# Five dense feed-forwards: the output banks are opened by the first step's second product instead of by four products of zeros, and the first two steps stand ahead of the loop

## The chip, the core and the metric

One core of a Trainium2 chip runs the whole program in one launch. TensorE (PE) multiplies, and writes eight banks of PSUM of 128 x 512 float32 each. VectorE (DVE), ScalarE (ACT) and GpSimd (POOL) work beside it, and SyncE (SP) issues the loads of the weights. Each engine works through its own queue of instructions in order, and the queues meet only at semaphores. The metric is the device time of one execution in microseconds (us); a version's time is the median of its runs. Two versions are told apart here from about 0.2% on.

## What is computed

Two transformer blocks, then two more of another kind (DEPTH is 2 for each), over 256 tokens of width 1024 in float32. The part that the change touches is the dense feed-forward, a SwiGLU of width 2816. It runs five times: in the first block (with a gate), and twice in each of the two last blocks (halved).

```python
def swiglu(x, w_gate, w_up, w_down):
    return (jax.nn.silu(x @ w_gate) * (x @ w_up)) @ w_down
...
    f = swiglu(h, ffn_w_gate[l // 2], ffn_w_up[l // 2], ffn_w_down[l // 2])
    x = x + g2[:, None] * f
...
for l in range(DEPTH):
    x = x + 0.5 * swiglu_2(rmsnorm(x, ffn1_norm[l]), ffn1_w_gu[l], ffn1_w_down[l])
    ...
    x = x + mix
    x = x + 0.5 * swiglu_2(rmsnorm(x, ffn2_norm[l]), ffn2_w_gu[l], ffn2_w_down[l])
return x
```

## The kernel before, in words

**Precision.** Every float32 operand is split into a high and a low float32r part, and `passes` (L387) makes one product of three: high by high, low by high, high by low. Its matmuls all carry line L390. The three have a `start` flag on the first one, which overwrites the bank instead of adding to it, where `first` is true.

**Weights.** SP loads the weights in units of 128 x 1024 into twelve buffers `raw`. `split_one` (L358) makes a unit ready: ACT copies it to `hi` (L367), then DVE subtracts to get `lo` (L369). There are six buffers of each, so a unit can be split once PE has released the unit six before it (`unit_free`).

**A feed-forward** (`ffn_steps`, L700) goes over the 2816 hidden columns in eleven steps of 256. A step's first product (`pe_gate_up`) takes four units, gate and up side by side, for token tile 0 into bank 0 and for tile 1 into bank 1: 24 matmuls of 512 columns each. ACT makes `silu_g` (L564), DVE multiplies by the up half (`hid`, L572 or L574). Then PE turns `hid` into bank 2 with four transposes (`pe_turn`, L585), ACT and DVE split that into `hidT` (L593, L595), and the second product (`pe_down`, L598: two units, 24 matmuls) adds the step's share into banks 4 to 7, which hold the output of both token tiles through all eleven steps.

**The pipeline.** Step n's queue on PE is: first product for tile 0 of step n; transposes of step n-1; first product for tile 1 of step n; second product of step n-1. DVE's queue in that step is: `hid` of tile 1 of step n-1, two units of `lo`, `hidT_lo`, `hid` of tile 0 of step n, four units of `lo`.

**The head.** Ahead of the steps stands step 0's first product, which takes in the normalised tokens as they come. After it `zero_y` (L688) opens banks 4 to 7: four matmuls of a 1 x 128 by a 1 x 512 bfloat16 tile of zeros, with `start` set, so that every `pe_down` may add. On ACT and DVE the queue there reads: `silu_g` and `hid` of tile 0, the four units of step 1 (`split_to`, L738), late additions of the stage before (`run_late`), and whatever `behind` brings: `odd_tables` in the feed-forward that stands ahead of the last mixer, which is seventeen small operations on `tables_sb` and a memset on DVE, and `even_tables` in the first of the four `ffn_2`.

**The loop.** Steps 1 and 2 to 9 and 10 go in pairs (`round_of`). In the four calls from `ffn_2` the first four pairs are trips of a loop with a branch on PE, ACT and DVE (L746), and the last pair stands behind it in straight code. In block 1's feed-forward, which also sums conditioning weights (`aside`), the first pair already stands ahead of the loop, and the loop has three trips. SP has a loop of its own.

**Names below.** The five places where `zero_y` stood are called places 1 to 5, at 198, 1339, 1638, 1827 and 2153 us of the span. Place 1 is block 1's; place 4 is the one with `odd_tables`.

Of the kernel before, what the change touches and what calls it, by code (L numbers as in the profile page):

```python
# [40 lines left out]
SLAB = 512  # L41
RAW, SPL = 12, 6
UNITS_GU, UNITS_D = 4, 2
# [61 lines left out]
def program(nc, io, out):  # L105

    sp, act, pe, dve = nc.sync, nc.scalar, nc.tensor, nc.vector
    SP, ACT, PE, DVE = (Engine(nc, q, n) for q, n in
                        ((sp, "sp_count"), (act, "act_count"), (pe, "pe_count"), (dve, "dve_count")))
# [97 lines left out]
    col_at, n = {}, 0  # L207
# [4 lines left out]
    row_at, n = {}, 0  # L212
# [3 lines left out]
    tab_at, n = {}, 0  # L216
# [43 lines left out]
    def split_end(u):  # L260

        return raw_of(u) + 1
# [116 lines left out]
    def split_to(n):  # L379
        while st["split"] < min(n, total):  # L380
            split_one()
# [5 lines left out]
    def passes(bank, left, right, first, last):  # L387

        for n, (a, b) in enumerate(((0, 0), (0, 1), (1, 0))):
            ins = pe.matmul(bank, left[a], right[b], start=first and n == 0, stop=last and n == 2)  # L390
        return ins
# [7 lines left out]
    bank_mark = [()] * 8  # L399
# [136 lines left out]
    def pe_gate_up(t, u, g, lap, turned=None):  # L536
        if g > 0:
            pe.wait_ge(ffn["ev"].hid, 2 * (g - 1) + t + 1 + 4 * lap)
        for j in range(UNITS_GU):
            if t == 0:  # L540
                pe.wait_ge(lo_done, split_end(u + j) + 12 * lap)
            w = unit(u + j)
            for kk in range(2):
                k = 2 * j + kk
                if turned:
                    PE.need(turned["marks"][t][k])
                ins = passes(psum[t][:, :], [a[:, k, t * P:(t + 1) * P] for a in aT],
                             [r[:, kk, :] for r in w], k == 0, k == KD - 1)
            if t == 1:
                ins.then_inc(unit_free, 1)  # L550
            elif j == UNITS_GU - 1:
                ins.then_inc(ffn["ev"].gu, 1)
            if t == 0 and turned and j == turned.get("at", 1):
                turn_second(turned)

    def silu_mul(t, u_end, g, lap, weight, scale=None):

        if t == 0:
            act.wait_ge(ffn["ev"].gu, g + 1 + 2 * lap)
        else:  # L560
            act.wait_ge(unit_free, u_end + 12 * lap)
        if g > 0:
            act.wait_ge(ffn["ev"].hid, 2 * (g - 1) + t + 1 + 4 * lap)
        act.activation(silu_g[:, t, :], psum[t][:, 0:STEP_F], ACTF.Silu,  # L564
                       scale=scale(t) if scale else 1.0).then_inc(ffn["ev"].silu, 1)
        dve.wait_ge(ffn["ev"].silu, 2 * g + t + 1 + 4 * lap)
        if g > 0:
            dve.wait_ge(ffn["ev"].turned, g + 2 * lap)
        up = psum[t][:, STEP_F:2 * STEP_F]
        weight = weight or scale  # L570
        if weight is None:
            ins = dve.tensor_tensor(hid[:, t, :], silu_g[:, t, :], up, ALU.mult)  # L572
        else:
            ins = dve.scalar_tensor_tensor(out=hid[:, t, :], in0=silu_g[:, t, :], scalar=weight(t),  # L574
                                           in1=up, op0=ALU.mult, op1=ALU.mult)
        ins.then_inc(ffn["ev"].hid, 1)

    def pe_turn(g, lap):

        pe.wait_ge(ffn["ev"].hid, 2 * g + 2 + 4 * lap)  # L580
        if g > 0:
            pe.wait_ge(ffn["ev"].lo, g + 2 * lap)
        for f in range(2):
            for t in range(NT):
                ins = pe.transpose(psum[2][:, f * S + t * P:f * S + (t + 1) * P],  # L585
                                   hid[:, t, f * P:(f + 1) * P], ident)
        ins.then_inc(ffn["ev"].turned, 1)

    def hidT_split(u_before, g, lap):

        act.wait_ge(ffn["ev"].turned, g + 1 + 2 * lap)
        act.wait_ge(unit_free, u_before + 12 * lap)
        act.activation(hidT[0][:, :], psum[2][:, :], ACTF.Copy).then_inc(ffn["ev"].hi, 1)  # L593
        dve.wait_ge(ffn["ev"].hi, g + 1 + 2 * lap)
        dve.tensor_tensor(hidT[1][:, :], psum[2][:, :], hidT[0][:, :].bitcast(F32),  # L595
                          ALU.subtract).then_inc(ffn["ev"].lo, 1)

    def pe_down(u, g, lap):  # L598

        pe.wait_ge(ffn["ev"].lo, g + 1 + 2 * lap)  # L600
        for f in range(2):
            pe.wait_ge(lo_done, split_end(u + f) + 12 * lap)
            w = [s[(u + f) % SPL] for s in (hi, lo)]
            for t in range(NT):
                for half in range(2):
                    ins = passes(psum[4 + 2 * t + half][:, :],
                                 [a[:, f * S + t * P:f * S + (t + 1) * P] for a in hidT],
                                 [r[:, half * SLAB:(half + 1) * SLAB] for r in w], False, False)
            ins.then_inc(unit_free, 1)

    def pe_down_tile(u, t, last):
# [70 lines left out]
    def look_ahead(n):  # L682

        for _ in range(n):
            if st["split"] < total:
                split_one()

    def zero_y(banks=range(4, 8)):  # L688

        for b in banks:  # L690
            PE.need(*bank_mark[b])
            pe.matmul(psum[b][:, :], zeros[:, 0:P], zeros[:, :], start=True, stop=False)
# [7 lines left out]
    def ffn_steps(turned=None, weight=None, scale=None, final=False, aside=None, dense=False, behind=lambda: None):  # L700

        begin, end = aside or (lambda *n: None, lambda *n: None)
        g0, u0, lap = ffn["g"], st["use"], st["lap"]
        rounds = (STEPS - 1) // 2
        head = 1 if aside else 0
        looped = rounds - 1 - head

        def step(g, u, lap, n, i, last=False):  # L710
            pe_gate_up(0, u, g, lap)
            silu_mul(1, u, g - 1, lap, weight, scale)
            look_ahead(UNITS_D)
            pe_turn(g - 1, lap)
            hidT_split(u, g - 1, lap)
            end(n - 1, i)
            begin(n, i, 0)
            pe_gate_up(1, u, g, lap)
            silu_mul(0, None, g, lap, weight, scale)
            look_ahead(UNITS_GU)  # L720
            if not last:
                pe_down(u + UNITS_GU, g - 1, lap)
                begin(n, i, 1)

        def round_of(g, u, lap, i, n=1, last=False):
            for b in range(2):
                step(g + b, u + b * (UNITS_GU + UNITS_D), lap, n + b, 2 * i, last and b == 1)


        pe_gate_up(0, u0, g0, lap, turned)  # L730
        if scale:
            ACT.need(turned["r"])
            DVE.need(turned["r"])
        silu_mul(0, None, g0, lap, weight, scale)
        pe_gate_up(1, u0, g0, lap, turned)
        if dense:
            zero_y()
        split_to(u0 + UNITS_GU + UNITS_GU)  # L738
        run_late()
        behind()  # L740
        g, u = g0 + 1, u0 + UNITS_GU
        if aside:
            round_of(g, u, lap, 0)
            g, u = g + 2, u + RAW
        split = st["split"]
        with nc.Fori(0, looped, engines=compute) as i:  # L746
            st["lap"] = lap + i
            round_of(g, u, lap + i, i, 1 + 2 * head)
        st["lap"], st["split"] = lap, split + RAW * looped
        g, u = g + 2 * looped, u + RAW * looped  # L750
        round_of(g, u, lap, 0, STEPS - 2, True)
        g, u = g + 2, u + RAW - UNITS_D

        silu_mul(1, u, g - 1, lap, weight, scale)

        def at_end():
            look_ahead(UNITS_D)
        marks = pe_downs_last(u, g - 1, at_end)
        ffn["g"], st["use"] = g, u + 2 * UNITS_D
        return marks  # L760
# [45 lines left out]
    m = PE.did(pe.transpose(psum[3][:, 0:c_at + KD], vec_rows[0:c_at + KD, :], ident[0:c_at + KD, 0:c_at + KD]))  # L806
    c_mark = ACT.run([m], act.activation, c_cols[:, :], psum[3][:, c_at:c_at + KD], ACTF.Silu)
    m = DVE.run([c_mark], dve.tensor_copy, cols[:, 0:n_cols], psum[3][:, 0:n_cols])
# [16 lines left out]
    def run_late(n=9):  # L825


        while late and n:
            late.pop(0)()
            n -= 1  # L830
# [1808 lines left out]
    def experts_on_all_tokens():  # L2639
# [55 lines left out]
        hidT_split(u, g - 1, 0)  # L2695
        look_ahead(UNITS_D)
        pe_down(u, g - 1, 0)
        st["use"] = u0 + NE * FFN_UNITS
        assert st["split"] == split - 2 + NE * FFN_UNITS
# [369 lines left out]
```

## Time and profile before

| what | value |
|---|---|
| three runs, median | 2332.11 us (2331.55 to 2333.23) |
| the profiled execution, its own time | 2333.91 us |
| its span in the profile | 2332.3 us |
| granted TensorE clock, mean | 0.987 |
| PE busy | 2248.4 us, 96% of the span |
| DVE busy | 1709.7 us, 73% |
| ACT busy | 1396.8 us, 60% |
| POOL busy | 27.8 us, 1% |

Each engine's busy time is a share of one span, so the engines overlap. The granted clock is that of TensorE alone: 1.00 is 2.4 GHz, 0.50 is 1.2 GHz. The profiled execution lies 1.80 us over the median and 0.68 us over the longest of the three runs. Its span is 1.6 us shorter than its time.

### The profile page before, as it was taken

Reading aid. Unit: us, or ns where it says so; the run is one execution under the profiler, and the core shown is the slowest. Engines: PE = TensorE matmul, PEld = TensorE weight load, DVE = VectorE, ACT = ScalarE, POOL = GpSimd, SP = SyncE. Lnnn points to the kernel's source line nnn. Section 1 sums busy time; section 2 is a strip of 40 time slices with the busy share of each in tenths; the row PEclk is TensorE's granted clock in tenths of the full one; section 3 lists DMA queues with packets and bytes.
Section 4 is the critical chain, followed back from the end, with each engine's and each line's share of the span. In section 5 each row is a group of like instructions: output and inputs, shape, how many; then the busy total and the mean of one; then the engine's idle time right before and its main releaser. Section 6 shows DMA issues by size and latency. Waiting matters only on the chain.

```text
span 2332.3 us, 34496 instructions
## 1 busy us (share of the span) xinstructions
PE 2248.4 (96%) x10532; PEld 1856.5 (80%) x10532; DVE 1709.7 (73%) x2245; ACT 1396.8 (60%) x2046; POOL 27.8 (1%) x56
## 2 busy tenths in 40 slices
PE   7999999999999999999999999999999999879999
PEld 6877887787888888888887788877888888767887
DVE  6877777868989999999999855576555655754554
ACT  4545445557787787787777744475544544665443
POOL 0000110000000000000000000000000000000000
PEclk9999999998999999999999999999999999989999
DMA  9776885848999999999999865543656555412661
GB/s 383 268 225 208 307 290 203 284 137 241 363 353 366 350 350 367 351 366 354 353 359 354 280 206 184 187 158 121 199 180 192 170 184 175 155 51 77 203 197 54
DMA packets 403943, 571.54 MB, mean 245 GB/s; under 512 B 27868, under 2 KB 324376, under 8 KB 403832
## 3 DMA queue, kind: packets, MB, share of 16 engines
q1 hardware_dynamic: 394360, 543.28, 69.5%
q0 software_dynamic: 6304, 22.62, 3.1%
q10 hardware_dynamic: 3168, 4.25, 0.5%
q8 instruction: 60, 0.98, 0.2%
q14 instruction: 51, 0.42, 0.1%
HBM read 568.99 MB, written 1.05 MB: 244 GB/s over the span
## 4 chain that ended last, share of the span: by engine, by line
PE 84%; DVE 9%; ACT 4%; issue 2%; DMA 0%; SPq 0%; DVEq 0%; ACTq 0%
PE bank L390 76%; DVE lo L369 3%; DVE acc_sum L312 1%; PE bank L585 1%; ACT hi L367 1%; PE bank L2747 1%; ACT xn L102 1%; DVE aT_lo L102 1%; PE bank L1912 1%; PE bank L2874 1%; DVE small L102 1%; PE bank L2816 0%; ACT aT_hi L102 0%; PE bank L350 0%; DVE x_res L102 0%
## 5 line engine op out<-in xcount | busy, mean ns | idle before, releaser
L369 DVE TENSOR_TENSOR lo<-raw,hi 128x1024 fp32r<-128x1024 f32 x981 | 1158.5, 1221 | 173.6 <-ACT hi L367 156.6
L367 ACT ACTIVATE hi<-raw 128x1024 fp32r<-128x1024 f32 x981 | 987.3, 1054 | 92.5 <-PE bank L390 91.8
L390 PE MATMUL bank<-hi,aT_hi 128*128 128x512 f32 (+1 forms) x2016 | 811.5, 403 | 14.4 <-DVE aT_lo L102 9.2
L390 PE MATMUL bank<-hi,aT_lo 128*128 128x512 f32 (+1 forms) x2016 | 789.3, 392 | 0.0
L390 PE MATMUL bank<-lo,aT_hi 128*128 128x512 f32 (+1 forms) x2016 | 787.8, 391 | 0.0
L390 PEld LDWEIGHTS bank<-hi,aT_hi 128*128 128x128 f32 x2016 | 381.7, 189 | 97.3 <-issue 9.6
L390 PEld LDWEIGHTS bank<-hi,aT_lo 128*128 128x128 f32 x2016 | 381.3, 189 | 81.4
L390 PEld LDWEIGHTS bank<-lo,aT_hi 128*128 128x128 f32 x2016 | 382.4, 190 | 74.4 <-issue 1.9
L390 PE MATMUL bank<-hi,hidT_hi 128*128 128x512 f32 x792 | 309.7, 391 | 0.9 <-DVE hidT_lo L2755 0.9
L390 PE MATMUL bank<-hi,hidT_lo 128*128 128x512 f32 x792 | 308.3, 389 | 0.0
L390 PE MATMUL bank<-lo,hidT_hi 128*128 128x512 f32 x792 | 308.3, 389 | 0.0
L390 PEld LDWEIGHTS bank<-hi,hidT_hi 128*128 128x128 f32 x792 | 148.7, 188 | 31.4 <-DVE hidT_lo L2755 1.2
L390 PEld LDWEIGHTS bank<-hi,hidT_lo 128*128 128x128 f32 x792 | 148.7, 188 | 31.2
L390 PEld LDWEIGHTS bank<-lo,hidT_hi 128*128 128x128 f32 x792 | 148.7, 188 | 30.3
L574 DVE SCALAR_TENSOR_TENSOR hid<-silu_g,r_keep,bank 128x256 f32<-128x256 f32 x88 | 41.8, 475 | 140.2 <-ACT silu_g L564 139.7
L564 ACT ACTIVATE silu_g<-bank,r_keep 128x256 f32<-128x256 f32 x88 | 41.5, 471 | 161.3 <-PE bank L390 161.2
L593 ACT ACTIVATE hidT_hi<-bank 128x512 fp32r<-128x512 f32 x50 | 29.9, 598 | 175.5 <-PE bank L585 175.5
L595 DVE TENSOR_TENSOR hidT_lo<-bank,hidT_hi 128x512 fp32r<-128x512 f32 x50 | 34.6, 691 | 126.6 <-ACT hidT_hi L593 126.6
L2735 ACT ACTIVATE silu_g<-bank 128x256 f32<-128x256 f32 x88 | 33.9, 385 | 112.8 <-PE bank L390 112.8
L312 DVE SCALAR_TENSOR_TENSOR acc_sum<-raw,c_cols,acc_sum 128x512 f32<-128x512 f32 x92 | 68.9, 749 | 3.8 <-DMA raw<-ada_units 1.3
L2753 ACT ACTIVATE hidT_hi<-bank 128x256 fp32r<-128x256 f32 x88 | 34.0, 386 | 52.7 <-PE bank L2747 52.7
L1069 DVE SCALAR_TENSOR_TENSOR acc_sum<-ada_slot,c_cols,acc_sum 128x512 f32<-128x512 f32 x70 | 52.6, 751 | 2.6
(322 smaller groups left out, 1526.5 us busy)
## 6 DMA issues: line engine op xcount, KB each, us to landing
raw<-moe_w_gate SPq DMA_DIRECT2D x352, 256.0 KB
raw<-moe_w_up SPq DMA_DIRECT2D x352, 256.0 KB
raw<-moe_w_down SPq DMA_DIRECT2D x176, 512.0 KB
raw<-ffn_w_gu SPq DMA_DIRECT2D x352, 256.0 KB
raw<-ffn_w_down SPq DMA_DIRECT2D x110, 512.0 KB
raw<-ada_units SPq DMA_DIRECT2D x56, 512.0 KB
raw<-w_in SPq DMA_DIRECT2D x56, 512.0 KB
ada_slot<-ada_units POOLq DMA_DIRECT2D x40, 512.0 KB, 5.0
```

The lines of the kernel that those rows point to most:

```text
L102: return self.did(op(*args, **kw))
L312: ins = dve.scalar_tensor_tensor(out=acc[:, :], in0=src, scalar=c, in1=acc[:, :], op0=ALU.mult, op1=ALU.add)
L367: act.activation(hi[u % SPL][:, :], raw[r % RAW][:, :], ACTF.Copy).then_inc(hi_done, 1)
L369: dve.tensor_tensor(lo[u % SPL][:, :], raw[r % RAW][:, :], hi[u % SPL][:, :].bitcast(F32), ALU.subtract).then_inc(lo_done, 1)
L390: ins = pe.matmul(bank, left[a], right[b], start=first and n == 0, stop=last and n == 2)
L564: act.activation(silu_g[:, t, :], psum[t][:, 0:STEP_F], ACTF.Silu, scale=scale(t) if scale else 1.0).then_inc(ffn["ev"].silu, 1)
L574: ins = dve.scalar_tensor_tensor(out=hid[:, t, :], in0=silu_g[:, t, :], scalar=weight(t), in1=up, op0=ALU.mult, op1=ALU.mult)
L593: act.activation(hidT[0][:, :], psum[2][:, :], ACTF.Copy).then_inc(ffn["ev"].hi, 1)
L595: dve.tensor_tensor(hidT[1][:, :], psum[2][:, :], hidT[0][:, :].bitcast(F32), ALU.subtract).then_inc(ffn["ev"].lo, 1)
L1069: ins = dve.scalar_tensor_tensor(out=acc[:, :], in0=src, scalar=c, in1=acc[:, :], op0=ALU.mult, op1=ALU.add)
L2735: act.activation(silu_g[:, g % 2, :], psum[g % 2][:, 0:STEP_F], ACTF.Silu).then_inc(ev.silu, 1)
L2753: act.activation(hidT[0][:, 0:S], psum[2][:, 0:S], ACTF.Copy).then_inc(ev.hi, 1)
```

## The change

`zero_y` is no longer called in the dense feed-forwards (its definition stays, for another routine). `pe_down` has an argument `first`, true in step 1 alone: it waits for the last readers of banks 4 to 7, and its first unit's matmuls set `start`, so that they overwrite. As step 1 now differs from the other steps, it can't be in the loop's body: `head` is 1 for all five, so the four calls from `ffn_2` have steps 1 and 2 in straight code, and their loops make three trips instead of four. Block 1's feed-forward had that shape already.

```diff
-    def pe_down(u, g, lap):
-
+    def pe_down(u, g, lap, first=False):
+
+        if first:
+            PE.need(*(m for b in range(4, 8) for m in bank_mark[b]))
         pe.wait_ge(ffn["ev"].lo, g + 1 + 2 * lap)
...
-                                 [r[:, half * SLAB:(half + 1) * SLAB] for r in w], False, False)
+                                 [r[:, half * SLAB:(half + 1) * SLAB] for r in w], first and f == 0, False)
...
-        head = 1 if aside else 0
+        head = 1
...
             if not last:
-                pe_down(u + UNITS_GU, g - 1, lap)
+                pe_down(u + UNITS_GU, g - 1, lap, n == 1)
...
         pe_gate_up(1, u0, g0, lap, turned)
-        if dense:
-            zero_y()
         split_to(u0 + UNITS_GU + UNITS_GU)
         run_late()
         behind()
         g, u = g0 + 1, u0 + UNITS_GU
-        if aside:
-            round_of(g, u, lap, 0)
-            g, u = g + 2, u + RAW
+        round_of(g, u, lap, 0)
+        g, u = g + 2, u + RAW
```

PE's queue at place 5 before, from the last matmuls of step 0 for tile 1 to the first of step 1 for tile 0 (`hi` and `lo` with their buffer numbers, the semaphores waited for in brackets, `ISA` and `REGISTER_ALU` are the loop's register work):

```order
L390 MATMUL bank1<-lo0,aT_hi 128x512
L390 MATMUL bank1<-hi0,aT_lo 128x512
L692 MATMUL bank4<-zeros 128x512
L692 MATMUL bank5<-zeros 128x512
L692 MATMUL bank6<-zeros 128x512
L692 MATMUL bank7<-zeros 128x512
L746 UNCONDITIONAL_BRANCH
L538 ISA
L541 ISA [waits dense_hid]
L390 MATMUL bank0<-hi1,aT_hi 128x512 [waits lo_done]
```

The same place in the changed kernel:

```order
L390 MATMUL bank1<-lo0,aT_hi 128x512
L390 MATMUL bank1<-hi0,aT_lo 128x512
L390 MATMUL bank0<-hi1,aT_hi 128x512 [waits lo_done,dense_hid]
L390 MATMUL bank0<-lo1,aT_hi 128x512
L390 MATMUL bank0<-hi1,aT_lo 128x512
```

The zeros, the branch and the register work are gone; step 1's first matmul waits for the same two things, `hid` of tile 0 and the unit in buffer 1, right behind step 0's last. The branch now stands behind step 2:

```order
L390 MATMUL bank7<-lo0,hidT_hi_54 128x512
L390 MATMUL bank7<-hi0,hidT_lo_55 128x512
L745 UNCONDITIONAL_BRANCH
L538 ISA
L541 ISA [waits dense_hid]
L390 MATMUL bank0<-hi1,aT_hi 128x512 [waits lo_done]
```

So the loop is entered between a second product and a first product, where its back branch also lands. DVE's queue at place 4 before, from `hid` of tile 0 of step 0 to `hidT_lo`:

```order
L574 SCALAR_TENSOR_TENSOR hid_53<-silu_g_52,r_keep,bank0 128x256 [waits dense_turned,dense_silu,dve_count]
L369 TENSOR_TENSOR lo2<-raw10,hi2 128x1024 [waits hi_done]
...
L102 TENSOR_TENSOR tables_sb<-tables_sb,rows 128x64 x8
L102 TENSOR_TENSOR tables_sb<-tables_sb,rows 128x32 x8
L102 TENSOR_TENSOR tables_sb<-rows 128x64
L102 MEMSET tables_sb 128x32
L746 UNCONDITIONAL_BRANCH
L566 ISA
L568 ISA [waits dense_silu]
L574 SCALAR_TENSOR_TENSOR hid_53<-silu_g_52,r_keep,bank1 128x256 [waits dense_turned]
L368 ISA
```

In the changed kernel the branch and the three `ISA` are gone from between these, and nothing else is moved: the units, the tables, and then `hid` of tile 1, for which step 1's transposes wait.

## Rows read from the trace of the kernel before

**Rows 1.** The page: busy time by engine; the chain that ended last, by engine.

```profile
PE 2248.4 (96%) x10532; PEld 1856.5 (80%) x10532; DVE 1709.7 (73%) x2245; ACT 1396.8 (60%) x2046; POOL 27.8 (1%) x56
...
PE 84%; DVE 9%; ACT 4%; issue 2%; DMA 0%; SPq 0%; DVEq 0%; ACTq 0%
```

**Rows 2.** Line L692, the zeros: duration in ns, first and last start.

```profile
L692 PE MATMUL bank<-zeros x20: 374/374/385, 197.6 to 2153.6; 1*128 1x512 bf16 x20
```

**Rows 3.** The chain that ended last: start us, us, what; places 1 and 3.

```profile
197.63 0.96 PE bank L692 x4
198.59 5.68 PE bank L390 x24
...
1637.91 0.96 PE bank L692 x4
1638.88 5.68 PE bank L390 x24
1644.56 0.44 PE bank L585 x4
1645.00 16.37 PE bank L390 x72
```

**Rows 4.** The same chain: steps 1, 2 and 9 behind place 2.

```profile
1349.06 16.37 PE bank L390 x72
1365.43 0.44 PE bank L585 x4
1365.87 16.36 PE bank L390 x72
...
1483.48 16.37 PE bank L390 x72
```

**Rows 5.** DVE in order of time, places 1, 3, 4 and 5: start, us, [idle before].

```profile
194.96 4.63 DVE L369 TENSOR_TENSOR lo<-raw,hi 128x1024 fp32r<-128x1024 f32 x4 [0.53 <-ACT hi L367]
...
1635.62 4.63 DVE L369 TENSOR_TENSOR lo<-raw,hi 128x1024 fp32r<-128x1024 f32 x4 [0.41 <-ACT hi L367]
1640.17 0.47 DVE L574 SCALAR_TENSOR_TENSOR hid<-silu_g,r_keep,bank 128x256 f32<-128x256 f32 x1
...
1830.41 1.98 DVE L102 TENSOR_TENSOR tables_sb<-tables_sb,rows 128x64 f32<-128x64 f32 x16
...
1832.49 0.44 DVE L574 SCALAR_TENSOR_TENSOR hid<-silu_g,r_keep,bank 128x256 f32<-128x256 f32 x1
...
2152.00 4.63 DVE L369 TENSOR_TENSOR lo<-raw,hi 128x1024 fp32r<-128x1024 f32 x4 [0.41 <-ACT hi L367]
2156.55 0.47 DVE L574 SCALAR_TENSOR_TENSOR hid<-silu_g,r_keep,bank 128x256 f32<-128x256 f32 x1
```

**Rows 6.** PE in order of time, places 4 and 5.

```profile
1833.34 0.60 PE L585 MATMUL bank<-tables_sb,hid 128*128 128x128 f32 x4
...
2152.61 0.39 PE L390 MATMUL bank<-hi,aT_lo 128*128 128x512 f32 x1
2152.93 1.03 PE L692 MATMUL bank<-zeros 1*128 1x512 bf16 x4
2153.89 0.50 PE L390 MATMUL bank<-hi,aT_hi 128*128 128x512 f32 x1
```

**Rows 7.** ACT, DVE and PE in order of time at place 2, [idle before <- releaser].

```profile
1338.85 1.28 ACT L564 ACT_TABLE_LOAD   x1
...
1346.95 0.48 DVE L574 SCALAR_TENSOR_TENSOR hid<-silu_g,r_keep,bank 128x256 f32<-128x256 f32 x1
...
1338.74 0.39 PE L390 MATMUL bank<-hi,aT_lo 128*128 128x512 f32 x1
1339.06 1.03 PE L692 MATMUL bank<-zeros 1*128 1x512 bf16 x4
1341.32 0.79 PE L390 MATMUL bank<-hi,aT_hi 128*128 128x512 f32 x1 [1.23 <-DVE hid L574]
...
1348.46 0.60 PE L585 MATMUL bank<-tables_sb,hid 128*128 128x128 f32 x4
```

**Rows 8.** Stretches at place 2: length, busy by engine, PEclk (granted clock), DMA.

```profile
1341.30:1344.70 3.40, 3.38 (x8) 2.73 (x9) 3.07 (x4) 3.40 (x5) 0.00 (x0) 0.51 0.86 261
1337.90:1341.30 3.40, 2.19 (x10) 0.98 (x8) 2.84 (x3) 3.37 (x4) 0.00 (x0) 0.99 0.20 56
```

**Rows 9.** DVE in order of time, behind the jump into the mixture of experts.

```profile
549.20 2.36 DVE L369 TENSOR_TENSOR lo<-raw,hi 128x1024 fp32r<-128x1024 f32 x2 [2.99 <-issue]
```

## The prediction

> **What bounds the kernel now.** The page comes first: PE is busy 96% of the span, and 84% of the chain that ended last is PE's [rows 1]. So a matmul that is taken out of PE's queue is worth its time, but only where PE's next instruction has nothing else to wait for. The second view is the line of the zeros: twenty matmuls, four at each of five places [rows 2]. The third is the chain at those places: it runs through the zeros at places 1, 3, 4 and 5, for 0.96 us each (two of them stand in [rows 3]). At place 2 it doesn't. The last views are DVE and PE in order of time around each place, since `hid` and the split weights come from DVE and set the earliest start of what stands behind the zeros [rows 5 to 7].
>
> **The zeros, where nothing else is late.** The chain at place 3 holds 0.96 us of zeros, then 24 matmuls in 5.68 us, up to the transposes. In full flow 72 matmuls take 16.37, so 24 take 5.46 [rows 3]. The zeros therefore cost 0.96 + 5.68 - 5.46 = 1.18 us: their own time, and 0.22 us for the restart behind them. PE would have this wherever step 1's first matmuls are ready 1.18 us sooner. They wait for `hid` of tile 0 and then, every six matmuls (1.36 us), for one more unit of `lo`; the transposes behind them wait for `hid` of tile 1.
>
> A rule of the Trainium skill speaks for less: its page TensorE: Matmul & The Clock Gate (Back-to-back issue gap) gives some 216 ns from one matmul of 512 columns to the next, by which the four would cost 0.86 us and the sum below about 2.7 us. The chain's row has 0.96 us for the four and shows the restart besides; the trace decides.
>
> So 1.18 us is what a place can give at most.
>
> **Place 1.** The four units stand in one run of 4.63 us from 194.96 [rows 5]: ends at about 196.2, 197.3, 198.5 and 199.6. PE would want them from 197.4 on, at 197.4, 198.8, 200.1 and 201.5. All are there. `hid` of tile 0 ends before that run starts. Gain 1.18.
>
> **Place 3.** The run starts at 1635.62 and ends at 1640.25 [rows 5]; PE would want the first unit at 1637.7 (it is there at 1636.85) and the last at 1641.8. `hid` of tile 1 ends at 1640.17 + 0.47 = 1640.64; the transposes would be wanted at 1644.56 - 1.18 = 1643.38. Gain 1.18.
>
> **Place 4.** Here `hid` of tile 1 stands behind the tables, 1.98 us of small operations, and DVE has no gap between them: it ends at 1832.49 + 0.44 = 1832.93 [rows 5]. Nothing ahead of it in DVE's queue waits for the zeros, so it doesn't move. The transposes start at 1833.34 [rows 6]; with a hand-over of 0.05 us they can start at 1832.98 at the earliest. Gain 0.36 instead of 1.18: the rest becomes a wait for DVE of about 0.8 us.
>
> **Place 5.** The run of `lo` starts late here, at 2152.00, so its first unit ends at 2152.00 + 4.63 / 4, plus the overlap of one with the next, at about 2153.22 [rows 5]. PE's last matmul of step 0 starts at 2152.61 and its first of step 1 now at 2153.89 [rows 6]. Without the zeros it would be wanted at 2152.61 + 0.23 = 2152.84, finds the unit missing, and starts at 2153.27. The next units end 1.13 us apart against a need every 1.36, so they hold nothing up. `hid` of tile 1 ends at 2157.02 [rows 5], the transposes are wanted at about 2158.9. Gain 2153.89 - 2153.27 = 0.62.
>
> **Place 2.** PE idles 1.23 us behind the zeros until `hid` of tile 0 is there, at 1341.32; ahead of that `hid` ACT has a table load of 1.28 us [rows 7]. The zeros are hidden here. Taking them out makes PE's wait longer, from 1338.97 on, and moves nothing. Gain 0. What can change is the clock: from 1341.3 to 1344.7 the granted clock was 0.51, that is 1.2 GHz, with eight matmuls in it, after a stretch at 0.99 in which PE had its last few products, the four zeros and the idle time, 2.19 us busy of 3.40 [rows 8]. I take it that the clock does the same again, since the products ahead of the wait and its end stay. Both other ways are among the rivals.
>
> **The bank opening.** Setting `start` on the first matmul of a bank adds no instruction; each step's first product opens banks 0 and 1 in this way, inside the 72 that take 16.37 us [rows 4]. Cost 0. The wait for the banks' last readers moves from the zeros to the second product of step 1, some 11 us later; those readers are DVE's late additions, which are queued ahead of the `lo` units above. Cost 0. Nothing but PE's own products is queued behind that wait.
>
> **The loop.** Steps 1 and 2 in straight code, one trip less, in four feed-forwards. Behind place 2, step 1 (entered by the loop's branch), step 2 (which ends in the back branch) and step 9 (straight code) take 16.37, 16.36 and 16.37 us for their 72 matmuls [rows 4]. In place 1, where no branch stands behind the zeros, and in place 3, where one does, the same 5.68 us follow [rows 3]. So branch, register work and straight code cost PE nothing that shows in 0.01 us. The branch's new place, between a second product and the next first, is where the back branch lands already. On ACT and DVE the branch goes from ahead of `hid` of tile 1, where DVE has no gap at place 4 anyway. Sum 0, between -0.1 and +0.1. SP's loop and its loads are unchanged; SP issues by the releases of DVE, which keep their order.
>
> **The sum.** 1.18 + 0 + 1.18 + 0.36 + 0.62 = 3.34 us. Behind each place a step of 16.8 us is PE's alone, so the lead is kept to the feed-forward's end. The profiled execution would go from a span of 2332.3 to 2329.0 and from its own time of 2333.91 to 2330.6. The median of the runs stands 1.80 us under that execution; the gain is taken off the median: 2332.11 - 3.34 = 2328.8, which is 0.14% less.
>
> **Rivals.**
>
> *The clock at place 2 recovers.* If the low stretch doesn't come, 24 matmuls take 5.46 plus the restart of 0.12 from 1341.32 and the transposes are wanted at 1346.9. `hid` of tile 1 ends at 1346.95 + 0.48 = 1347.43, so they start at 1347.48 instead of 1348.46 [rows 7]: 0.98 us more, in all 4.3, time 2327.8. For it: the clock falls in steps that needn't fall alike in every execution. Against: PE has 2.35 us of nothing there, more than before.
>
> *It stays low longer.* That longer idle time speaks for it. The page TensorE: Matmul & The Clock Gate (Loop structure matters more than you think) says that a long wait between products takes the clock down; the trace agrees with 0.51 behind this wait. One more such stretch of eight matmuls costs 8 x 0.2 = 1.6 us: gain 1.7, time 2330.4.
>
> *The waits at places 4 and 5 don't bind.* If ACT and DVE, rid of the loop's register work, come earlier or the trace's row misleads, all four places give 1.18: gain 4.7, time 2327.4, and 2326.4 with the clock of the first rival. Against: DVE's queue shows no gap at place 4, and at place 5 the run starts behind ACT's table loads, which the change leaves.
>
> *The change moves the cost instead of removing it.* If opening four banks is what costs, step 1's second product pays it, and the time stays at 2332.1. Against: the rows of full flow, which open two banks a step.
>
> *New straight code stalls a queue (slower).* In this trace DVE once stands 2.99 us with nothing but "issue" ahead of it, behind the jump into the mixture of experts [rows 9]. If each of the four longer heads met one such stall, 4 x 2.99 - 3.34 = 8.6 us are lost: 2340.8. It decides from 0.84 us for each of the four on. Against: steps behind the loop's end are straight code too and lose nothing [rows 4].
>
> **How the numbers follow.** Forecast 0.50; clock recovers 0.13; clock low longer 0.13; the two waits don't bind 0.11; cost only moved 0.06; stall 0.07. The difference that a measurement of this kernel can tell is about 0.2%, 4.7 us, so faster needs under 2327.4. The third rival gives that about every other time, the first sometimes, the forecast only by the scatter of the medians (the three runs span 1.7 us): 0.06 + 0.06 + 0.06 = 0.18. Slower by 0.2% is the stall alone, 0.07. Same holds 0.75. The range goes from the third rival with the clock, cut at 2326.7, to the longer low clock with half a microsecond of scatter, 2330.9; outside are the stall, half of "only moved", and the tail below.
>
> **What would show it.** No L692 rows in the feed-forwards. At places 1 and 3, 72-like flow from step 0's last to step 1's first matmul, and the transposes 1.2 us sooner after it. At place 4 a new PE wait for `hid` L574 of about 0.8 us ahead of L585. At place 5 a new PE wait for `lo` L369 of about 0.4 us. At place 2 a wait for `hid` of about 2.3 us and the first matmul where it was relative to ACT's table load. Steps 1 and 2 still 16.8 us. The forecast is wrong if these waits are missing, if the steps around the moved branch are longer than the rest, or if the clock has other low stretches than before.

## The result, and the profile after

| | before | after |
|---|---|---|
| median of 20 runs | 2332.0 us (2327.94 to 2336.64) | 2326.48 us (2320.7 to 2328.55) |
| ratio, 95% interval | | 0.9973 (0.9967 to 0.9979) |
| profiled execution: its time, its span | 2333.91, 2332.3 us | 2325.37, 2323.8 us |
| granted clock, mean | 0.987 | 0.989 |
| PE busy | 2248.4 us | 2239.0 us |

The medians are 5.5 us apart, and the ratio says 4.9 to 7.7 us, about 6.3. The forecast was 3.3 us, and 2326.48 us lies 0.2 us under its range. The direction was right and the size was not.

The places first. The chain at places 1 and 3 after, where [rows 3] had the zeros and 5.68 us:

```profile
191.33 11.18 PE bank L390 x48
202.51 0.44 PE bank L585 x4
...
1625.40 13.64 PE bank L390 x60
1639.05 0.44 PE bank L585 x4
1639.49 16.37 PE bank L390 x72
```

The zeros are gone and the products run on without a seam, 60 of them in 13.64 us, 0.227 each, as in full flow.

PE at places 4 and 5, which answers to [rows 6]. At place 4 in order of time, from step 0's last product to the transposes; the last two rows are the chain's at place 5:

```profile
1820.97 0.39 PE L390 MATMUL bank<-hi,aT_lo 128*128 128x512 f32 x1
1821.73 0.47 PE L390 MATMUL bank<-hi,aT_hi 128*128 128x512 f32 x1 [0.37 <-DVE lo L369]
...
1827.06 0.39 PE L390 MATMUL bank<-hi,aT_lo 128*128 128x512 f32 x1
1827.48 0.66 PE L585 MATMUL bank<-tables_sb,hid 128*128 128x128 f32 x4
...
2145.34 5.73 PE bank L390 x24
2151.07 0.44 PE bank L585 x4
```

DVE in order of time at the same two places, which answers to [rows 5]:

```profile
1820.36 4.63 DVE L369 TENSOR_TENSOR lo<-raw,hi 128x1024 fp32r<-128x1024 f32 x4 [0.41 <-ACT hi L367]
1824.91 1.98 DVE L102 TENSOR_TENSOR tables_sb<-tables_sb,rows 128x64 f32<-128x64 f32 x16
...
1826.99 0.44 DVE L574 SCALAR_TENSOR_TENSOR hid<-silu_g,r_keep,bank 128x256 f32<-128x256 f32 x1
...
2143.97 4.63 DVE L369 TENSOR_TENSOR lo<-raw,hi 128x1024 fp32r<-128x1024 f32 x4 [0.41 <-ACT hi L367]
```

At both places PE now waits about 0.37 us for the first unit of `lo`, which ends about 1.2 us after the run's start. At place 5 the prediction had this wait. At place 4 it had another: it looked for 0.8 us ahead of the transposes, for `hid` of tile 1. They do start right after that `hid`, at 1827.48 against 1826.99 + 0.44 = 1827.43. But in full flow they would start 0.23 us after the last product's start of 1827.06, at 1827.29, so this wait costs only about 0.2 us; the rest of the predicted wait went into the one for `lo`, which the prediction hadn't looked at there.

Place 2, PE in order of time, then the granted clock behind the wait (length, busy by engine, PEclk, DMA), which answer to [rows 7] and [rows 8]:

```profile
1335.46 0.39 PE L390 MATMUL bank<-hi,aT_lo 128*128 128x512 f32 x1
1337.98 0.50 PE L390 MATMUL bank<-hi,aT_hi 128*128 128x512 f32 x1 [2.13 <-DVE hid L574]
...
1344.06 0.66 PE L585 MATMUL bank<-tables_sb,hid 128*128 128x128 f32 x4 [0.30 <-DVE hid L574]
...
1337.98:1341.38 3.40, 3.40 (x15) 2.78 (x16) 3.02 (x4) 3.40 (x5) 0.00 (x0) 1.00 0.88 255
```

Without the zeros PE waits 2.13 us, and step 1 starts no sooner behind step 0. But the clock held at 1.00, fifteen products ran in the stretch instead of eight, and the transposes met `hid` of tile 1. In this trace that is the first rival.

**Where all of it went.** The traces can be cut at the five places, from step 0's last product to the start of the transposes of step 1, and between them. The lengths in us, from the starts of these two kinds of rows; the last mixer stands between places 4 and 5, and the mixture of experts between 1 and 2:

| kernel | place 1 | 1 to 2 | place 2 | 2 to 3 | place 3 | place 4 | 4 to 5 | place 5 |
|---|---|---|---|---|---|---|---|---|
| before | 6.87 | 1134.63 | 9.72 | 289.07 | 6.86 | 6.87 | 319.27 | 6.86 |
| after | 5.68 | 1133.11 | 8.60 | 289.15 | 5.67 | 6.51 | 317.11 | 6.31 |

From 3 to 4 both take 182.1, and from place 5 to the end 172.8 to 172.9. The profile's spans differ by 8.5 us: 0.6 ahead of place 1, 1.19 + 1.19 + 0.36 + 0.55 = 3.29 at the four places, 1.12 at place 2, 1.5 in the mixture of experts and 2.2 in the last mixer, whose code is the same.

The last two are the clock. The last mixer before and after, the same products in the chain (start us, us, what), then the clock over them:

```profile
2085.09 1.76 PE bank L1912 x8
2086.86 0.85 PE bank L1893 x4
2087.71 1.45 PE bank L2161 x8
...
2085.00:2090.00 5.00, 4.91 (x26) 4.74 (x27) 2.13 (x4) 0.68 (x1) 0.00 (x0) 0.66 0.00 0
```

```profile
2078.70 1.10 PE bank L1911 x8
2079.81 0.45 PE bank L1892 x4
2080.25 0.87 PE bank L2160 x8
...
2078.60:2083.60 5.00, 4.90 (x36) 4.49 (x36) 3.51 (x8) 1.24 (x2) 0.00 (x0) 1.00 0.02 5
```

Twenty matmuls took 4.06 us at a clock of 0.66 and 2.42 us at 1.00. So 1.6 us of the difference are here. The other low stretches of the mixer moved too; they gave and took up to about 1 us each, and leave the rest of the 2.2. The start of the mixture of experts, before and then after:

```profile
550.00:560.00 10.00, 8.06 (x30) 6.49 (x31) 9.19 (x11) 6.15 (x9) 0.00 (x0) 0.83 0.76 244
```

```profile
550.00:560.00 10.00, 9.73 (x45) 8.05 (x46) 10.00 (x12) 7.29 (x10) 0.00 (x0) 1.00 0.93 300
```

### The profile page after: what moved, and what is told of

It is laid out like the page before. It is cut to its first block, busy times and chain, and to the rows that moved or that the text cites. A ratio compares the mean times of both kernels' runs of the same rounds, so it can differ in the third digit from the quotient of the medians.

```text
span 2323.8 us, 34265 instructions
## 1 busy us (share of the span) xinstructions
PE 2239.0 (96%) x10512; PEld 1851.1 (80%) x10512; DVE 1709.1 (74%) x2245; ACT 1396.7 (60%) x2046; POOL 27.9 (1%) x56
## 4 chain that ended last, share of the span: by engine, by line
PE 83%; DVE 9%; ACT 5%; issue 3%; DMA 0%; SPq 0%; ACTq 0%; DVEq 0%
PE bank L390 75%; DVE lo L369 3%; DVE acc_sum L312 1%; ACT hi L367 1%; PE bank L585 1%; PE bank L2746 1%; ACT xn L102 1%; ACT aT_hi L102 1%; DVE aT_lo L102 1%; PE bank L2873 1%; DVE small L102 1%; DVE x_res L102 1%; PE bank L2815 0%; PE bank L1911 0%; PE bank L1868 0%
```

## The experiments

Theory A held that the places give what DVE leaves them and the rest is the clock's; theory B, that the straight code saves something itself. After the first four runs A was sharpened to C (the clock's low stretches meet the kernel elsewhere when it comes sooner) against D (only the places count, and a stage's length hangs on its own code or on chance).

**The changed kernel again.** No edit.

> The changed kernel once more, for a second trace. Theory A (four places gain what DVE leaves them, and the rest of the difference is TensorE's granted clock in stretches that lie elsewhere): the same starts relative to each place as in the first trace of it (transposes of step 1 follow step 0's last matmul after 5.68 us at places 1 and 3, with a DVE wait ahead of them at place 4, and a wait of 0.3 to 0.4 us for lo at places 4 and 5), but another set of low-clock stretches; time 2326.5 within 2 us. Theory B (the longer straight-line head itself saves something): the same local starts, and the same set of low-clock stretches.

Measured 2325.44 us (7 runs), 0.9972 (0.9961 to 0.9983). The places read 5.67, 9.68, 5.67, 6.51 and 6.30 us, the stages 1133.03 (1 to 2) and 317.09 (4 to 5). At the four places it repeats to 0.02 us, and so does the shorter last mixer. At place 2 the clock was low this time, behind the same wait:

```profile
1338.79:1342.19 3.40, 3.40 (x8) 2.67 (x9) 3.01 (x4) 3.40 (x5) 0.00 (x0) 0.53 0.84 271
```

So what place 2 gave in the first trace can't be put down to the change.

**The loop alone.**

```diff
 (kernel before)
-        head = 1 if aside else 0
+        head = 1
...
-        if aside:
-            round_of(g, u, lap, 0)
-            g, u = g + 2, u + RAW
+        round_of(g, u, lap, 0)
+        g, u = g + 2, u + RAW
```

> The kernel before with steps 1 and 2 ahead of the loop in all five feed-forwards, the zeros kept. Theory A: the loop costs nothing, the time is that of the kernel before, 2332.0, within 1 us. Theory B: straight code itself brings the 1 to 2 us that the sum of the places leaves open, 2330 to 2331.

Measured 2333.08 us (12 runs), 1.000 (0.9991 to 1.001). Places 6.87, 9.71, 6.86, 6.87, 6.87; stages 1134.66 and 319.27. The chain at place 3 is that of [rows 3] to 0.01 us:

```profile
1637.92 0.97 PE bank L692 x4
1638.88 5.68 PE bank L390 x24
1644.56 0.44 PE bank L585 x4
```

In the rows straight code, the branch and the register work are worth nothing, to 0.03 us in any of these stretches. The ratio alone would leave 2 us open either way, as much as theory B asked for, so it is by the rows that theory B falls.

**Zeros at place 2 alone.** This edit and its kin put four products of zeros back at chosen places of the changed kernel, each closed at once; step 1 overwrites them.

```diff
         pe_gate_up(1, u0, g0, lap, turned)
+        place[0] += 1
+        if place[0] in (2,):
+            for b in range(4, 8):
+                PE.need(*bank_mark[b])
+                pe.matmul(psum[b][:, :], zeros[:, 0:P], zeros[:, :], start=True, stop=True)
```

> The changed kernel with four products of zeros put back at place 2 alone; they close their groups and the second product overwrites them. Theory A, first form (place 2 hides the zeros, and the clock there falls or holds by chance): the first matmul of step 1 starts where it did, relative to ACT's table load; time within 1 us of the changed kernel. Second form (the zeros bring the clock down behind them): the granted clock is near 0.5 in the 3 us behind the wait, as in the kernel before, and the transposes start about 1 us later than in the changed kernel: time 1 us longer than the changed kernel.

Measured 2324.76 us (6 runs), 0.9966 (0.9954 to 0.9977). Place 2 took 8.61 us:

```profile
1336.11 0.39 PE L390 MATMUL bank<-hi,aT_lo 128*128 128x512 f32 x1
1336.43 1.03 PE L743 MATMUL bank<-zeros 1*128 1x512 bf16 x4
1338.64 0.50 PE L390 MATMUL bank<-hi,aT_hi 128*128 128x512 f32 x1 [1.18 <-DVE hid L575]
...
1338.64:1342.04 3.40, 3.40 (x15) 2.78 (x16) 3.01 (x4) 3.40 (x5) 0.00 (x0) 1.00 0.92 268
```

Step 1 starts 2.53 us after step 0's last product with the zeros and 2.52 without: they were hidden there. And with them the clock held. The second form of the theory, that the zeros bring it down, falls.

**Parts of the change.** The same edit with the zeros back at places 2 to 5, so that they are gone at place 1 alone, and with them back at places 1 and 2:

> The changed kernel with the zeros put back at places 2 to 5, so that they are gone at place 1 alone. By the places: 1.19 us under the kernel before. Theory C (clock downstream): besides, the stretch from place 1's transposes to place 2's last product of step 0 takes 1133.0 to 1133.6 us and not 1134.6, 1.0 to 1.6 us more: span about 2329.5 in the profile. Theory D (only the places count, the rest is chance): that stretch is 1134.6 as often as not, and the median of the runs is 2331.3.

> The changed kernel with the zeros put back at places 1 and 2, so that they are gone at places 3, 4 and 5. By the places: 1.19 + 0.36 + 0.56 = 2.11 us under the kernel before. Theory C: the stretch behind place 1 is 1134.6 us as in the kernel before, with low clock in the first 15 us of the mixture of experts, and the one from place 4 to place 5 is under 319.3 us, by 0 to 3.7 us, since it begins 1.55 us sooner. Theory D: 319.3 and a median of 2330.4.

Gone at 1: 2327.32 us (12 runs), 0.9977 (0.9968 to 0.9986). Gone at 3, 4 and 5: 2328.53 us (12 runs), 0.9981 (0.9972 to 0.9989). The two parts give 0.23% and 0.19%, the whole 0.27%: they don't add, and each is more than its places (1.2 us is 0.05%, 2.1 us is 0.09%). Theory D's medians, 2331.3 and 2330.4, are missed both times. Theory C doesn't reach the first either: the one place and at most 1.6 us behind it are 2.8 us, and 0.23% is 5.4, with 3.3 as the least that its interval allows. The traces: the first has 5.67 at place 1 and 6.86, 6.87, 6.87 at 3 to 5, with 1133.06 and 319.28 for the stages; the second 6.87 at place 1 and 5.68, 6.52, 6.31, with 1133.46 and 317.11. The 1134.6 that theory C expected of the second didn't come, though its zeros at place 1 were there. The mixer is long in the first and short in the second, as theory C wants of the second. Its middle, in the first and then in the second:

```profile
2083.30:2088.30 5.00, 4.88 (x26) 4.70 (x27) 2.15 (x4) 0.68 (x1) 0.00 (x0) 0.66 0.00 2
```

```profile
2081.00:2086.00 5.00, 4.94 (x36) 4.49 (x36) 3.51 (x8) 1.28 (x2) 0.00 (x0) 1.00 0.01 2
```

**Delays.** The changed kernel with products of full size behind step 0 of one place, which nothing uses:

```diff
+    def fill(n):
+        for i in range(n):
+            PE.need(*bank_mark[4 + i % 4])
+            pe.matmul(psum[4 + i % 4][:, :], aT[0][:, 0, 0:P], aT[0][:, 0:2, :].rearrange("p k s -> p (k s)"), start=True, stop=True)
...
         pe_gate_up(1, u0, g0, lap, turned)
+        place[0] += 1
+        fill({3: 5}.get(place[0], 0))
```

> The changed kernel with a delay: five extra products of 512 columns (aT with itself, into output banks that step 1 overwrites) behind step 0 at place 3, 1.14 us of PE's queue. Theory C (TensorE's clock goes down and up at times that don't move with the kernel, so a stage with many waits of PE, the last mixer above all, takes 316.5 to 317.1 or 319.3 us by where it stands to them, and a gain upstream is followed by 2 us more there): the stretch from place 4's transposes to place 5's last product of step 0 goes from 317.1 back to about 319.3 us, as in the kernel before, or at least changes by over 0.5 us, though nothing in it is changed. Theory D (the mixer's length hangs on the code): it stays 317.1, and the profile's span grows by 1.1 us.

> The same with fifteen products, 3.41 us. Theory C: the stretch from place 4 to place 5 is 316.5 to 319.3 us by where it comes to stand, and need not be longer than with five. Theory D: 317.1 us.

> The changed kernel with the five products, 1.14 us, at place 1 instead, so that nearly its gain there is given back. Theory C: the stretch from place 1's transposes to place 2's last product of step 0, 1133.0 to 1133.6 us in the changed kernels and 1134.6 in those with the zeros, goes to another value between these, most likely back to 1134.6, with the granted clock near 0.9 again in the first 15 us of the mixture of experts. Theory D: it stays 1133.1.

| | places 1 to 5 | 1 to 2 | 4 to 5 | median | ratio |
|---|---|---|---|---|---|
| 5 at place 3 | 5.68, 9.66, 6.80, 6.50, 6.29 | 1133.14 | 316.59 | 2326.35 (10 runs) | 0.9973 (0.9964 to 0.9982) |
| 15 at place 3 | 5.67, 8.60, 9.07, 6.50, 6.30 | 1133.05 | 315.57 | 2328.73 (10 runs) | 0.9984 (0.9974 to 0.9994) |
| 5 at place 1 | 6.81, 9.67, 5.67, 6.50, 6.29 | 1134.40 | 317.01 | 2327.58 (10 runs) | 0.998 (0.9971 to 0.999) |

With a delay of 1.13 us at place 3 the mixer was 0.5 us shorter, not 2.2 longer; with one of 3.40 us it was 1.5 us shorter, in one trace each, the second that of the fastest of its ten runs. So its length changes though nothing in it is changed, which theory D excludes; the guess of the direction was wrong.

What moves is the mixer against the clock's low stretches. Each of these windows begins with the mixer's second low stretch, in the kernel before and then in the changed one:

```profile
2051.20:2058.00 6.80, 6.50 (x22) 5.68 (x23) 3.23 (x4) 1.77 (x3) 0.00 (x0) 0.50 0.25 77
```

```profile
2047.20:2050.60 3.40, 3.40 (x16) 3.13 (x14) 2.48 (x3) 0.36 (x1) 0.00 (x0) 0.50 0.10 27
```

Counted from place 2's transposes (at 1348.46 and 1344.06) they begin 702.8 and 703.1 us later. In all eleven traces whose code from place 2 to place 5 differs by zeros or delays alone it is 702.7 to 703.4 us. The stage from place 4 to 5 itself begins 484.9 to 485.1 us behind place 2's transposes with the zeros at places 3 and 4, 483.4 without them, and 484.4 and 485.7 with the two delays at place 3. So the gains and delays at places 3 and 4 shift the mixer against the low stretches, as theory C says. But what comes ahead of place 2 shifts both together: in the span the four stages of 319.3 us begin anywhere from 1830.83 to 1833.36 us. So theory C's words that the low stretches don't move with the kernel hold for what changes behind place 2 and fail for what changes ahead of it, and the gain at place 1 doesn't reach the mixer. Why the low stretches keep their distance to place 2 isn't shown; in the three traces with the bounds lifted, further below, it is another, 696.2 to 697.0 us.

The delay at place 1 brought 1134.40 and the low clock back to the mixture of experts, as was expected:

```profile
550.00:560.00 10.00, 10.00 (x39) 8.01 (x39) 8.65 (x10) 6.51 (x9) 0.00 (x0) 0.83 0.98 318
```

**The kernel before again.**

> The kernel before once more, for a second trace of it. If the last mixer's length hangs on where the kernel stands to the clock's low stretches, and that repeats from launch to launch: 319.3 us from place 4's transposes to place 5, as in the three traces with the zeros at places 3 to 5, against 316.5 to 317.1 in the others. If it was chance: any value from 315.6 to 319.3. The places themselves: 6.87, 9.7, 6.86, 6.87, 6.86 us from step 0's last product to the transposes.

Measured 2333.45 us (10 runs), 1.0009 (1.0 to 1.0018). Places 6.86, 9.69, 6.87, 6.87, 6.86. The last mixer took 319.30 us, and the stage from 1 to 2 took 1133.73, with the clock at 1.00 from 550 to 560 us: this one changes from launch to launch of the same kernel. The mixer doesn't. Its stage begins at 1830.83 us here and at 1833.34 in the first trace, and the clock over the same twenty matmuls is 0.66 again:

```profile
2082.49:2087.49 5.00, 4.87 (x26) 4.71 (x26) 2.16 (x4) 0.68 (x1) 0.00 (x0) 0.66 0.00 0
```

**Lifting the two bounds.** The waits that held places 4 and 5 down are DVE's; this edit of the changed kernel takes away what makes them. `normed_plain`, where one more unit is now split, stands ahead of places 3 to 5 and ahead of the two mixers, five times in all and not four:

```diff
         run_late()
-        behind()
         g, u = g0 + 1, u0 + UNITS_GU
         round_of(g, u, lap, 0)
+        behind()
...
         marks = [tile(0)[0], None]
         run_late()
-        split_to(st["use"] + 4)
+        split_to(st["use"] + 5)
```

> The changed kernel with the two DVE bounds lifted: one more unit is split ahead of the second tile's norm in the four plain feed-forward heads that have it, and the table work behind step 0 (even_tables, odd_tables) stands behind step 2. By the bounds named in the prediction: place 4 then gives 1.2 us instead of 0.36 (0.8 more), place 5 gives 1.2 instead of 0.6 (0.6 more), place 2's transposes no longer wait for hid of tile 1 (0.3 to 0.4 more where the clock holds). In all 1.7 us under the changed kernel, 2324.8. If those waits did not set the end there, no difference.

Measured 2322.05 us (5 runs), 0.9957 (0.9944 to 0.997). Places 4 and 5 took 5.68 and 5.67 us, full flow, against 6.51 and 6.31. The chain at place 4 and DVE there:

```profile
1817.87 11.57 PE bank L390 x51
1829.44 0.44 PE bank L585 x4
...
1822.99 3.50 DVE L369 TENSOR_TENSOR lo<-raw,hi 128x1024 fp32r<-128x1024 f32 x3 [0.41 <-ACT hi L367]
1826.40 0.47 DVE L574 SCALAR_TENSOR_TENSOR hid<-silu_g,r_keep,bank 128x256 f32<-128x256 f32 x1
```

Three units stand behind `hid` of tile 0 instead of four, `hid` of tile 1 follows them at once, and PE has no wait. That is 0.83 + 0.64 us, as the two bounds said; the two halves of the edit weren't tried apart. The median is 2322.05 us where 2324.8 was expected, so something else gives too. The stage behind place 2 takes 287.40 us instead of 289.1: in the mixer there PE no longer waits 0.58 us for DVE, as it did at 1552 us in the kernel before, and the clock's low stretches stand elsewhere. At place 2 itself the clock was low (9.70 us).

**And the wait at place 2 kept busy.** The same with `fill({2: 8}.get(place[0], 0))`, in two runs:

> The version that lifts the two DVE bounds, with eight such products, 1.8 us, in PE's wait at place 2. They end before hid of tile 0 is there, so the first matmul of step 1 starts where it did. If the low clock there comes from PE's idle time, it is 1.00 behind the wait, and step 0's last real product to the transposes takes 8.2 to 8.6 us instead of 9.7: up to 1.1 us less than the same version without them, 2321 to 2322. If the clock falls as before, no difference.

> The version with both DVE bounds lifted and eight products in the wait at place 2, once more. Place 2 from step 0's last real product to the transposes 8.1 us with the granted clock at 1.00, again, if the products hold the clock; near 9.2 us or more if that was chance. Places 1 and 3 to 5 at 5.67 us. Median 2320.6 within 1.5 us.

Measured 2320.58 us (6 runs), 0.995 (0.9936 to 0.9964), and 2319.54 us (5 runs), 0.9953 (0.9938 to 0.9967). Place 2 took 8.10 and 8.08 us:

```profile
1333.51 0.39 PE L390 MATMUL bank<-hi,aT_lo 128*128 128x512 f32 x1
1333.74 1.97 PE L540 MATMUL bank<-aT_hi 128*128 128x512 f32 x8
1336.01 0.50 PE L390 MATMUL bank<-hi,aT_hi 128*128 128x512 f32 x1 [0.30 <-DVE hid L580]
...
1336.00:1339.40 3.40, 3.39 (x15) 2.80 (x16) 3.00 (x4) 3.40 (x5) 0.00 (x0) 1.00 0.88 274
```

The clock held both times. But it also held in four of the twelve traces without them (8.60 or 8.61 us), two of these with the idle wait of 2.1 us, so that the products did it isn't shown. The version is the fastest tried by its medians. The first interval lies under that of the change (0.9967 to 0.9979), the second touches it, and both overlap that of the changed kernel again (0.9961 to 0.9983) and that of the version without the eight products.

## Why the prediction was wrong, point by point

**Places 1, 3, 4 and 5: the gains right, one wait wrong.** Forecast 1.18, 1.18, 0.36 and 0.62, measured 1.19, 1.19, 0.36 and 0.55. At place 5 the hand-over was mis-sized: PE starts about 0.13 us after `lo` ends (2143.97 + 1.24, then 2145.34), and 0.05 was taken. At place 4 the prediction left out that the first unit of `lo` is late there too: it forecast a wait of 0.8 us for `hid` ahead of the transposes, and the trace has 0.37 for `lo` ahead of step 1 and about 0.2 for `hid`. The gain came out at 0.36 all the same, since `hid` of tile 1 still sets the end; without the tables the place would have given about 0.55, as place 5 did, and not 1.18. The sum, 3.34, became 3.29 in the first trace and 3.30 and 3.31 in the two others with nothing added at these places. The version with the bounds lifted confirms that DVE held both places: with its part out of the way they run at full flow.

**The cost of a group of zeros: right.** 0.96 us and a restart. By the 216 ns that the Trainium skill's page TensorE: Matmul & The Clock Gate (Back-to-back issue gap) gives for an isolated matmul the four would have cost 0.86; full flow here is 0.227 a product, and a group with its restart is worth 1.19.

**Place 2: right on the zeros.** They were hidden, with 2.52 us between the two steps in the first trace of the changed kernel and 2.53 with zeros. The forecast took the clock there to fall again, and left the other ways to rivals: 8.6 us in the first trace, 9.68 in the second, of one kernel. The same page of the Trainium skill (Loop structure matters more than you think) has a long wait bring the clock down. Behind this wait of 2.1 us the traces show both 1.00 and 0.53, so the wait alone doesn't decide it.

**The loop and the bank opening: right.** The loop's rows are the same to 0.03 us, with a ratio of 1.000 (0.9991 to 1.001). Step 1 behind place 3 has 16.37 us for its 72 products after the change as before, with the four banks opened in it; that refutes the rival in which the cost only moves. No stage is longer by the 3 us of a stall, which refutes the slower one.

**The step that failed is in "The sum"**: the gain of the places "is taken off the median", which puts the clock behind them at nothing. That holds only if all that stands behind them takes as long as before. The feed-forwards do, to 0.1 us, but the last mixer doesn't: 317.11 instead of 319.27 us, with a clock of 1.00 in place of 0.66 over the same twenty matmuls. In the four traces with zeros at place 4 it is 319.27, 319.27, 319.28 and 319.30; in the ten without them it is 315.57 to 317.11, in seven of them with the stage's own code unchanged. With 3.3 us of the places this makes 5.5 us, which is the difference of the medians. Where the mixture of experts has the low clock at 550 us it takes 1134.4 to 1134.7 us, elsewhere 1133.0 to 1133.7. The same sum comes near the version with the zeros gone at places 3 to 5 (4.3 us, measured 4.4). It fails for the one with the zeros gone at place 1 (1.2 us, 2.8 with the mixture of experts, measured 5.4), so that 3.3 and 2.2 are all of the median's 5.5 us is not shown. The prediction looked for the clock's part at place 2 alone, where the change takes work out, and its last paragraph named "other low stretches than before" as a way to be wrong, without a price or a place in the range. A range with the mixer's 2.2 us in it would have held the result.

**The rivals.** The clock at place 2 recovered in the first trace of the changed kernel (8.6 us) and fell in the second (9.68); it never stayed low longer. "The waits at places 4 and 5 don't bind" gave a time, 2327.4, nearer to the measured one than the forecast's, and is refuted by the rows: DVE holds PE at both places, by 0.83 and 0.64 us. A trace was needed to tell a right number from a right reason.

**What is shown and what isn't.** Shown: the places' terms; that the loop is free; that the last mixer's code takes 315.6 to 319.3 us, with its granted clock; that its low stretches keep their distance to place 2 while the gains and delays at places 3 and 4 move the mixer against them. Not shown: what holds them at that distance, and where a given shift leads, up or down. The medians of the parts also fall lower than their own profiled executions make likely (the profiled execution with the zeros gone at place 1 alone has a span of 2330.6 us, and the median of its runs is 2327.32), so other stages have their share, which single traces don't give.

## What to carry to other kernels

A few matmuls taken out of a saturated TensorE queue were worth their own time and the restart behind them here, and no more than the next operand's lead; read that lead per place, since it cut 1.19 us to 0.36 and 0.55. Check each operand in turn: at place 4 two were late, and the prediction saw one. Then look at what begins sooner because of them: a stage with many waits of TensorE can change through its clock by an amount like that of the edit (2.2 us against 3.3), and the range has to hold that. And giving an operand a longer lead (one split more ahead, side work one step later) brought 0.83 and 0.64 us at places 4 and 5, more than taking the zeros out had brought there.

## What was not expected of the hardware

The same code of one stage took 319.27 to 319.30 us in four traces and 315.57 to 317.11 in seven, by the granted clock in it (0.66 or 1.00 over the same twenty matmuls, 4.06 or 2.42 us). The clock's second low stretch in it began 702.7 to 703.4 us behind place 2's transposes in all eleven, through gains and delays between the two and with place 2 up to 6.7 us apart in the span. And with a delay of 1.13 us ahead of it the stage was 0.5 us shorter; the medians with and without that delay are 2326.35 and 2326.48 us.
